# Layer boundaries rebuilt tile by tile, the pooling stage turned into matmuls with small tables, and earlier loads of the next stage's panels

**Profile.** The page is one execution under the profiler, slowest core; times in us unless marked ns, Lnnn a source line. Parts: engine busy times, 40 slices in busy tenths (PEclk is TensorE's granted clock), DMA queues, the critical chain, the costliest instruction groups (busy, mean ns, idle before and its releaser), DMA issues. The chain is left out here.

```text
span 1511.7 us, 18113 instructions
## 1 busy us (share of the span) xinstructions
PE 1421.4 (94%) x6557; PEld 734.8 (49%) x6557; DVE 773.6 (51%) x1909; ACT 326.8 (22%) x731; POOL 88.3 (6%) x97
## 2 busy tenths in 40 slices
PE   6998998999779999899999999999999998999996
PEld 3334535444345443466666666445443445554442
DVE  1245204654667544676666666216554475146546
ACT  1105304111333101421111111013111305241111
POOL 0000011000210001000000000000001010110002
PEclk9999999999999999999999999999999998999998
DMA  9979957899896998845555555247998921038995
GB/s 380 406 303 372 421 230 320 350 424 421 340 380 270 423 422 344 290 140 180 177 171 173 170 174 204 100 179 302 423 423 347 390 108 63 9 158 337 423 423 222
DMA packets 124341, 430.56 MB, mean 285 GB/s; under 512 B 7424, under 2 KB 63584, under 8 KB 86752
## 3 DMA queue, kind: packets, MB, share of 16 engines
q1 hardware_dynamic: 108880, 390.64, 66.3%
q10 hardware_dynamic: 11920, 26.24, 4.5%
q0 software_dynamic: 3456, 12.58, 2.4%
HBM read 407.90 MB, written 21.53 MB: 284 GB/s over the span
## 5 line engine op out<-in xcount | busy, mean ns | idle before, releaser
L1031 PE MATMUL bank<-gate_up_weights,hT_gathered 128*64 128x512 f32 (+1 forms) x1280 | 253.7, 593 | 0.0
L864 PE MATMUL bank<-panel,hT 128*128 128x512 f32 x384 | 168.0, 597 | 3.3 <-DMA panel<-in_ret_w_in 2.4
L1031 PEld LDWEIGHTS bank<-gate_up_weights,hT_gathered 128*64 128x64 f32 (+1 forms) x1280 | 81.1, 132 | 164.6 <-issue 164.6
L1045 PE MATMUL bank<-down_weights,actT 128*64 128x512 f32 (+1 forms) x640 | 138.5, 603 | 2.5 <-ACT actT L2258 2.5
L1485 DVE SCALAR_TENSOR_TENSOR ada_sums<-panel,cond_columns,ada_sums 128x384 f32<-128x384 f32 x224 | 121.2, 610 | 0.0
L864 PEld LDWEIGHTS bank<-panel,hT 128*128 128x128 f32 x384 | 73.4, 192 | 92.8 <-issue 88.5
L675 PE MATMUL bank<-panel,hT 128*128 128x512 f32 x240 | 105.1, 595 | 1.8 <-ACT hT L2039 1.8
L675 PE MATMUL bank<-panel,oT 128*128 128x512 f32 x192 | 84.3, 595 | 1.3 <-ACT oT L2162 1.3
L1016 PE MATMUL bank<-h_hi,P 128*128 128x512 f32 x192 | 81.6, 425 | 0.0
L2245 ACT ACTIVATE silu<-bank 128x256 f32<-128x256 f32 x36 | 13.9, 385 | 290.1 <-PE bank L1031 290.1
L1317 DVE TENSOR_TENSOR residual_term<-bank,mixer_gate 128x512 f32<-128x512 f32 x24 | 16.4, 691 | 116.5 <-PE bank L675 71.0
(11 more groups left out here) (351 smaller groups left out, 1964.6 us busy)
## 6 DMA issues: line engine op xcount, KB each, us to landing
gate_up_weights<-in_gate_up_halves SPq DMA_DIRECT2D x144, 1024.0 KB, 13.8
down_weights<-in_down_rows SPq DMA_DIRECT2D x72, 1024.0 KB, 13.7
panel<-in_ada_panels SPq DMA_DIRECT2D x54, 1024.0 KB
panel<-in_w_ada SPq DMA_DIRECT2D x16, 1536.0 KB
ada_panel_third<-in_ada_panels SPq DMA_DIRECT2D x18, 1024.0 KB
y_by_slot<-y_rows ACTq DMA_DIRECT2D x32, 512.0 KB, 8.2
panel<-in_ret_w_in SPq DMA_DIRECT2D x16, 1024.0 KB
panel<-in_attn_w_qkv SPq DMA_DIRECT2D x5, 2048.0 KB
```

The costliest lines, as they stand in the source:

```text
L864: last = PE.matmul(ps[t][:], hT[:, k, t * 128:(t + 1) * 128], panel[f % 2][:, k, :], start=k == 0, stop=k == KD - 1)
L1031: last = PE.matmul(ps[2][width * s:width * s + width, :], hg[:, j, k, width * s:width * s + width], gu_ring[w][:, 2 * k // KD, :, k % (KD ...
L1045: last = PE.matmul(ps[6 + half][width * s:width * s + width, :], actT[:, c, width * s:width * s + width], dn_ring[w][:, c, half * 512:half ...
```

**Old kernel.**

| | before |
|---|---|
| time, median of 3 runs | 1513.16 us (1509.03 to 1514.37) |
| the profiled execution's own time | 1513.5 us |
| its span in the trace | 1511.7 us |
| TensorE matmul busy | 1421.4 us (94%) |
| VectorE busy | 773.6 us (51%) |
| ScalarE busy | 326.8 us (22%) |
| GpSimd busy | 88.3 us (6%) |
| moved by DMA | 430.56 MB, mean 285 GB/s |

**Task.**

```python
def _pool_mixer(h, w, scale):
    ...
    for gi, win in enumerate(POOL_WINDOWS):          # 2, 4, 8, 16
        start = jnp.clip(t - win // 2, 0, L)
        end = jnp.clip(t + win - win // 2, 0, L)
        mean = (cs[end] - cs[start]) / (end - start)
        outs.append((mean - hf[..., lo:hi]).astype(h.dtype) @ w[gi])
    return jnp.concatenate(outs, axis=-1) * scale

for i in range(DEPTH):
    hp = _modulate(_rmsnorm(xp, norm1[i]), mp[0], mp[1])     # h * (1 + scale) + shift
    yp = mixer(hp)                                           # attention, pooling or retention
    xp = xp + mp[2] * yp
    hp = _modulate(_rmsnorm(xp, norm2[i]), mp[3], mp[4])
    xp = xp + mp[5] * _moe(hp, ...)                          # the same for the latent tokens xs
y_prompt, y_sample = _rmsnorm(xp, norm_f), _rmsnorm(xs, norm_f)
```

**Patch.** The pooling stage's window means minus the token are now a matrix product: a host-made table `k_pool` (per window 2 x 136 columns, with `REACH` = 8 and `SPAN` = 128 + 8) is multiplied from the normalised tokens on TensorE, in place of the transposes; VectorE and ScalarE only scale the result out of PSUM. VectorE's `pool` is gone. The five late products, the gate broadcasts and `pe_static_columns(5)` are set in another order around it. At all four layer ends VectorE finishes tile 0 (units, mean square) before the takes of tile 1, and so on tile by tile, and the gathers' destination buffers and waits differ. SyncE loads the next stage's first panels once the ninth row's gate/up products are done; the wait on `quads_done` stands behind these loads.

```diff
+        lo, hi = np.clip(s - win // 2, 0, n), np.clip(s + win - win // 2, 0, n)
+        inside = (s[:, None] >= lo[None, :]) & (s[:, None] < hi[None, :])
+        return inside * (np.float32(1) / (hi - lo).astype(np.float32)) - np.eye(n, dtype=np.float32)
+    pool = [np.concatenate([less_mean(DEC, w)[0:128, 0:SPAN], less_mean(DEC, w)[128:, DEC - SPAN:]], axis=1) for w in WINDOWS]
+    return {"k_base": base, "k_ret": ret, "k_rope": rope,
+            "k_pool": np.ascontiguousarray(np.stack(pool, axis=1)).astype(np.float32)}
...
     tmp_row = tmp[:].rearrange("p a n -> p (a n)")
-    ytok = [tmp_row, ybuf[:, 1, :], hgt[:], hg_rows[:, 1, :], tmp_row, hg_rows[:, 0, :]]
...
             if l:
                 sp.wait_ge(sem("row_gateup"), ROWS * l)
-                sp.wait_ge(sem("quads_done"), l)
                 if l % 3 == 2:
                     for s in (f, f + 1):
                         sp.wait_ge(*released(s - 2))
                         load_panel(sp, s, ret_qkv_source(0) if s == f else ret_gate_source(0))
-                else:
+                elif l % 3 == 0:
                     for s in range(f, f + min(n, 2)):
                         load_next(s)
             if l % 3 == 2:
                 for j in range(2):
                     load_ret_ada(l + 1, j, j)
+                sp.wait_ge(sem("quads_done"), l)
                 sp.wait_ge(sem("unit_sum"), 2 * TILES * (l - 1) + 2)
                 load_gates(l)
                 with sp.Fori(0, RH - 1) as h:
                 elif l == 1:
                     for idx in range(WOVEN, STATIC_ADA):
                         load_late(idx)
+                        if idx == WOVEN + 1:
+                            load_next(f)
                     last_late = {LATE[(idx - 2) % 3]: idx + 1 for idx in range(STATIC_ADA - 3, STATIC_ADA)}
                     load_row(sp, l, 0, 0, 1, tuple((sem("ada_product"), last_late[s]) for s in GU_OF[0]))
+                    sp.wait_ge(sem("quads_done"), l)
                     load_row_down(sp, l, 0, 0, 1)
                 else:
+                    sp.wait_ge(sem("quads_done"), l)
                     sp.wait_ge(sem("unit_sum"), 2 * TILES * (l - 1) + 2)
                     load_gates(l)
...
+    POOL_BANKS = (2, 3, 6, 5)
+    def pe_pool_turn(pe, l, t):
+        n = 2 * l
+        xs = x_scaled(n, t)
+        if t == 1:
+            pe.wait_ge(sem("moe_added"), TILES * l)
+        for half, scaled in enumerate(("xs_dve", "xs_act")):
+            pe.wait_ge(sem(scaled), TILES * n + t + 1)
+            for k in range(4 * half, 4 * half + 4):
+                lhs, g = xs[:, k * 128:(k + 1) * 128], k // 2
+                if t == 0:
+                    for lo, at in ((0, 0), (64, SPAN + REACH + 64)):
+                        last = PE.matmul(ps[half][:, k % 4 * 128 + lo:k % 4 * 128 + lo + 64], lhs, pool_m[:, g, at:at + 64],
+                                         start=True, stop=True)
+                    if k % 4 == 3:
+                        last.then_inc(sem("hT_ps"), 1)
+                elif t == 1:
+                    PE.matmul(ps[POOL_BANKS[g]][:, k % 2 * DEC:k % 2 * DEC + SPAN], lhs, pool_m[:, g, 0:SPAN],
+                              start=k % 2 == 0, stop=False)
+                else:
+                    for lo, hi in ((0, 2 * REACH), (2 * REACH, SPAN)):
+                        last = PE.matmul(ps[POOL_BANKS[g]][:, k % 2 * DEC + DEC - SPAN + lo:k % 2 * DEC + DEC - SPAN + hi], lhs,
+                                         pool_m[:, g, SPAN + lo:SPAN + hi], start=False, stop=k % 2 == 1 and hi == SPAN)
+                    if k % 2 == 1:
+                        last.then_inc(sem("hT_ps"), 1)
     def pe_pool(pe, l):
-        f = first_panel["mix", l]
-        pe_turn(pe, 2 * l, 1)
-        pe_turn(pe, 2 * l, 2)
-        for t in range(TILES):
-            pe_hT(pe, 2 * l, t)
+        f, n = first_panel["mix", l], 2 * l
+        pe.wait_ge(sem("table_landed"), 16)
+        pe_pool_turn(pe, l, 0)
+        pe_pool_turn(pe, l, 1)
+        pe_static_product(pe, WOVEN)
         pe.wait_ge(sem("mods_ready"), l + 3)
-        for idx in range(WOVEN, STATIC_ADA):
-            pe_static_product(pe, idx)
-            if idx == WOVEN + 1:
-                pe_gate_bc(pe, 2 * l, 2, (0, 1, 2, 3))
-            elif idx == STATIC_ADA - 2:
-                for i in range(4):
-                    pe.wait_ge(sem("gate_bc"), 8 * l + i + 1)
-                    pe_broadcast(i, 5, i // 2, i % 2).then_inc(sem("gate_ps"), 1)
+        pe.wait_ge(sem("hT_dve"), TILES * n + 1)
+        pe.wait_ge(sem("hT_act"), TILES * n + 1)
+        for i, bank in enumerate((0, 1, 4)):
+            pe_broadcast(bank, 2, i // 2, i % 2).then_inc(sem("gate_ps"), 1)
+        pe_pool_turn(pe, l, 2)
+        pe.wait_ge(sem("gate_bc"), 8 * l + 1)
+        pe_broadcast(0, 2, 1, 1).then_inc(sem("gate_ps"), 1)
+        pe_static_product(pe, WOVEN + 1)
         panel_landed(pe, f)
         for half in range(2):
-            if half == 1:
-                pe_static_columns(pe, 5)
             if half == 0:
+                pe.wait_ge(sem("gate_bc"), 8 * l + 4)
+                pe.wait_ge(sem("hT_dve"), TILES * (n + 1))
+            else:
+                pe.wait_ge(sem("hT_act"), TILES * (n + 1))
+                for i in range(4):
+                    pe_broadcast((6, 3, 4, 5)[i], 5, i // 2, i % 2).then_inc(sem("gate_ps"), 1)
+                for idx in range(WOVEN + 2, STATIC_ADA):
+                    pe_static_product(pe, idx)
                 pe.wait_ge(sem("gate_bc"), 8 * (l + 1))
-            pe.wait_ge(sem("pool_u"), 2 * half + 2)
             for t in range(TILES):
                 for g in range(2):
                     for c in range(2):
                         q = 2 * (2 * half + g) + c
                         last = PE.matmul(ps[3 * half + t][:, g * 256:(g + 1) * 256],
-                                         uT[:, q, POFF[t]:POFF[t] + 128], panel[f % 2][:, q, 0:256],
+                                         hT[:, q, t * 128:(t + 1) * 128], panel[f % 2][:, q, 0:256],
                                          start=c == 0, stop=c == 1)
                 last.then_inc(sem("proj_done"), 1)
+        pe_static_columns(pe, 5)
         pe_turn(pe, 2 * l + 1, 0)
...
+            n = 2 * l
+            dve.wait_ge(sem("hT_ps"), 2 * TILES * n + 1)
+            for k in range(4):
+                last = V.tensor_scalar(hT_out(k, 0), ps[0][:, k * 128:(k + 1) * 128], mod_col(1, k, 0), None, ALU.mult)
+            last.then_inc(sem("hT_dve"), 1)
+        def pool_latent(l):
+            n = 2 * l
+            for g in range(2):
+                dve.wait_ge(sem("hT_ps"), 2 * TILES * n + 3 + g)
+                for k in range(2 * g, 2 * g + 2):
+                    last = V.tensor_scalar(hT[:, k, SEQ:T], ps[POOL_BANKS[g]][:, k % 2 * DEC:k % 2 * DEC + DEC], mod_col(1, k, 1), None,
+                                           ALU.mult)
+                last.then_inc(sem("hT_dve"), 1)
         def residual(l):
...
-        def pool(l):
-            dve.wait_ge(sem("cleared"), 2)
-            dve.wait_ge(sem("hT_dve"), 3 * (2 * l + 1))
-            dve.wait_ge(sem("hT_act"), 3 * (2 * l + 1))
-            dve.wait_ge(sem("table_landed"), 16)
-            for g, win in enumerate(WINDOWS):
-                src = hp[:, 2 * g:2 * g + 2, :]
-                bufs, m, lo, hi = (win_a, win_b), 1, 0, PW
-                while m < win:
-                    a, b = (1, 0) if m == 1 else (m // 2, m // 2)
-                    lo, hi = lo + a, hi - b
-                    dst = bufs[0][:]
-                    step(V.tensor_tensor(dst[:, :, lo:hi], src[:, :, lo - a:hi - a], src[:, :, lo + b:hi + b], ALU.add))
-                    src, bufs, m = dst, bufs[::-1], 2 * m
-                dst = bufs[0][:]
-                step(V.tensor_tensor(dst[:, :, PAD:PW - PAD], src[:, :, PAD:PW - PAD],
-                                     icnt[:, g:g + 1, PAD:PW - PAD].broadcast_to([128, 2, PW - 2 * PAD]), ALU.mult))
-                V.tensor_tensor(uT[:, 2 * g:2 * g + 2, PAD:PW - PAD], dst[:, :, PAD:PW - PAD],
-                                hp[:, 2 * g:2 * g + 2, PAD:PW - PAD], ALU.subtract).then_inc(sem("pool_u"), 1)
-                dve.wait_ge(sem("pool_u"), g + 1)
...
                 V.tensor_tensor(ybuf[:, 0, o], ps[6 + half][:], grow[:, o], ALU.mult).then_inc(sem("row_y"), 1)
-            take(l, 2)
-            take(l, 3)
         def take(l, i):
             t, a = divmod(i, 2)
+            dve.wait_ge(sem("y_used"), 2 * TILES * l + i)
             dve.wait_ge(sem(f"y_gathered{i}"), 16 * (l + 1))
             V.scalar_tensor_tensor(x[:, t, :], ytok[i], rt[:, 403 + 3 * a + t:404 + 3 * a + t], x[:, t, :],
                                    ALU.mult, ALU.add).then_inc(sem("y_used"), 1)
-            dve.wait_ge(sem("y_used"), 2 * TILES * l + i + 1)
         def add_units(t, half):
...
+            dve.wait_ge(sem("y_used"), 2 * (TILES * l + t) + 2)
```

(151 more changed lines are left out.)

8 lines of the change are left out of this document (3 added, 5 removed).

**Forecast.** TensorE was taken to bound the program, chained at layer ends through VectorE, ScalarE, GpSimd and the gathers. Sum: 1513.2 - 7.5 (pooling stage) - 2 (layer 2) + 1 (layer 3) + 1.5 (end) = 1506.2 us; range 1498 to 1514.

**Effect.** Change in run time: +1.0%.

| | before | changed |
|---|---|---|
| time, median | 1512.19 us (1509.03 to 1514.37, 4 runs) | 1528.16 us (1526.15 to 1530.6, 4 runs) |
| ratio to before | | 1.0102, 95% interval 1.0081 to 1.0122 |
| the profiled execution's span | 1511.7 us | 1527.1 us |
| TensorE matmul busy | 1421.4 us | 1429.6 us |
| VectorE busy | 773.6 us | 754.0 us |

The kernel became 1.0% slower. VectorE does 19.6 us less work, and nothing of it shows in the time.

The account below looks back on a forecast made before the run.

Parts of the forecast that it names:

- the way to end slower: At three boundaries, early panels run against tile 0's gathers, each some microseconds slower; with tile 2's lost overlap, possibly 1516 us.
- tile 0 is ready about 3 us earlier, since two takes leave its path: Pooling stage: tile 0 about 3 us earlier, while tiles 1 and 2 are ready later than before.
- The new order, forecast to cost 1 us at layer 3 and 1.5 us at the end: Layer 3: 1 us lost to a wait between turns; the end: 1.5 us lost to VectorE waiting before a take.
- The pooling stage, forecast 7.5 us shorter: Pooling stage, 41.0 us before: expected to end about 7.5 us earlier.
- the panels must come earlier too: Pooling stage: removing VectorE's sums alone is not enough; panels must also come earlier, here by about 6 us.
- The 36 to 37 us for TensorE's work: Pooling stage: late products, pool products, broadcasts and columns, and 40 new two-pass matmuls take TensorE 36 to 37 us.
- small gaps: Pooling stage: tiles 1 and 2, ready later than before, open small gaps on TensorE; no size given.
- The 11 us for the table products: Pooling stage: 40 new matmuls of two passes each, at 0.136 us per small matmul, take 11 us.
- Layer 2, forecast 2 us gained: Layer 2's start: the 2.44 us panel wait and the slow matmuls behind it go; about 2 us remain as gain.
- Layer 3, forecast 1 us lost: Layer 3's start: tile 0 gains 1 us, but tile 2 stands behind tile 1's evacuation; 1 us lost.
- The end, forecast 1.5 us lost: At the end: VectorE waits for ScalarE's square of tile 0 (1.06 us) and mean square before the next take; 1.5 us lost.

**Why the prediction was wrong.**

The forecast was 1506 us; the measured time is 1528.16 us against 1512.19 before. In what follows, the mark is the start of the ninth row's down products, which every layer has at its end; a place "behind the mark" is counted from it, and a stretch runs from one layer's mark to the next one's, so that it holds one layer boundary. "The early loads" are SyncE's loads of the next stage's panels, moved ahead of the ninth row's end; "the new order" is the tile-by-tile order of takes, units, gathers and evacuations. The stretches in the profiled execution of each kernel, in us:

| | with the pooling stage | with layer 2's start | with layer 3's start | the end |
|---|---|---|---|---|
| before | 206.3 | 567.5 | 321.9 | 23.1 |
| only the pooling stage changed | 202.4 | 567.6 | 322.7 | 22.6 |
| and the new order | 203.3 | 570.6 | 323.2 | 27.0 |
| and the early loads (the changed kernel) | 209.2 | 570.7 | 326.8 | 25.6 |
| before, with the early loads alone | 212.8 | 567.4 | 327.3 | 23.3 |

Each row is one execution. At the end no panels are left to load, so the early loads change nothing there, and yet the two rows with the new order differ by 1.4 us: a difference of that size says nothing.

**The main cause: the early panels slow the gathers.** The forecast's sum left the gathers at their old speed, that is, it priced the early loads' effect on them at nothing. That the two would run against each other stood only as the way to end slower, at 1516 us. It is what happened, at a larger size. With the loads put back behind the ninth row the kernel took 1518.05 us, 10.1 less than the changed one; with the loads moved early in the otherwise unchanged kernel it took 1526.48 against 1513.11, 13.4 more. In 4 us at the first boundary, while the second gather was under way, the gathers moved 1.25 MB with 91.5% of the engines' time before, and 0.38 MB with 23.4% after; in the next 4 us they had 35.4%. The second take then starts 7.8 us behind the mark instead of 4.5, and with it the second half of the ninth row's results, the scatter and tile 0.

In those next 4 us the gathers sent 154 packets and the loads 150, and as the loads' packets are larger (7.2 KB against 3.7 KB, MB over packets), the loads took 64.5% of the time. That the engines divide themselves between queues in this way is also what the Trainium skill says: on the page "DMA: Bandwidth & Descriptors", section "Queues, rings and completion order", each engine takes packets in turn from the queues that have work. By that rule the counts are about equal while both have work, and there the trace agrees. In the 4 us ahead of them it was 100 packets of the gathers against 168, so the gathers got less than every second packet, and why is not shown.

**The step that failed first: "tile 0 is ready about 3 us earlier, since two takes leave its path".** It was 3.5 us later behind the mark (17.67 against 14.18). With the early loads undone it was 13.05, 1.1 us earlier than before, so 4.6 of the 6.5 us between forecast and trace go with the early loads. The rest lies largely on GpSimd. The forecast looked at VectorE's program and not at GpSimd's, where the sixth gather now waits for the third take and stands ahead of tile 0's root: in the changed kernel the mean square was ready at 408.68 and the root started at 411.12. With that gather freed as well, and no early loads, tile 0 was at 11.68, 2.5 us earlier than before. So taking two takes off tile 0's path does gain time, and what the forecast's path left out is the gather's speed and GpSimd's own order.

**The new order, forecast to cost 1 us at layer 3 and 1.5 us at the end.** It costs more: without the early loads, the kernel with the new order is 7.7 us slower than the one with the old (1518.05 against 1510.4). Freeing the sixth gather brought about 4 us (3.6 by the medians, 4.1 against before in each one's own set), and putting tile 1's evacuation back another 4.3. With both, the kernel took 1510.11 us, 3.5 under before in its set, so these two account for about the whole price.

**The pooling stage, forecast 7.5 us shorter.** The stretch with it grew by 2.9 us. Alone, without early loads and new order, it shortened the stretch by 3.9 us and the kernel by 2.7 us (1510.4 against 1513.11, ratio 0.9979, interval 0.996 to 0.9998). So the mechanism is right and about half as large, and "the panels must come earlier too" is wrong: this gain came without them. The 36 to 37 us for TensorE's work was close: in that kernel it is 37.5 us from the first table product to the end of the second pool product. The term that was missing is tile 0's: it is at 14.60 us behind the mark there, not 3 us earlier. In the changed kernel the same work takes 41.2 us, as the forecast's "small gaps" have one of 6.07 us, in which tile 1's product waits for tile 2's units; with the early loads undone it is 4.35. The 11 us for the table products met the 11.5 measured in part by luck: all were priced at 0.136 us, while the 64 narrow ones took 0.12 each and the 16 with 136 columns 0.25.

**Layer 2, forecast 2 us gained.** The wait of 2.44 us for the panel and the slow first projection did go, yet the stretch grew by 3.2 us. With the early loads alone it was unchanged, 567.4 against 567.5 us, so the late gathers cost about that gain; the rest is the order: with the early loads undone it was 570.6.

**Layer 3, forecast 1 us lost.** The mechanism was seen: tile 2's rows stand behind the evacuation of tile 1, a hole of 2.23 us between two turns that had none. It was priced at a net 1 us; the stretch grew by 4.9 us. Most of that is the gathers: 5.3 us with the early loads alone, 3.6 on top of the new order. Without the early loads the stretch grew by 1.3 us, near the forecast. Putting the evacuation back, at both boundaries, brought 4.3 us; at each, the time from tile 1's turn to the next projection fell from 5.0 to 2.8 us.

**The end, forecast 1.5 us lost.** 2.5 us in the two profiles; over all executions profiled, the five kernels with the new order need 25.1 to 28.1 us there and the three with the old one 22.6 to 23.3, so the order does cost here. The mean square's wait of 1.22 us is there as said. The sixth gather is issued 11.1 us behind the mark instead of 4.1, but nothing shows that this costs time at the end: in the two kernels that freed it, the stretch was 28.1 and 25.1 us.

The steps between the four kernels are -2.7 for the pooling stage, +7.7 for the order and +10.1 for the loads on top, 15.1 us of 16.0; the kernel before differs by the other 0.9 us between the two sets of runs (1512.19 and 1513.11). Another order of the steps would share it out otherwise, as the loads cost 13.4 us alone.

**What to carry to other kernels.**

Before a load is moved earlier, look at what the DMA queues carry in the time it moves into: here a saved wait of 2.44 us was bought with gathers that got a quarter to a third of the engines' time while they were the chain's next link. When one engine's order is changed, read the other engines' programs for waits on it: on GpSimd, tile 0's root stood behind the sixth gather and started 2.4 us after its mean square was ready. And two orders that look better by tile can still split a run of another engine: the two turns on TensorE had been together for free.

**What the runs showed of the hardware.**

TensorE's scatter of the ninth row's results, behind an idle, ran at a lower clock: at the first layer boundary of the changed kernel the granted clock was 1.00 over 398 to 402 us and 0.66 over 402 to 412 us (a mix of the 2.4 GHz and the 1.2 GHz level), after an idle of 3.01 and one of 1.99 us, and ten matmuls took 7.31 us; in the kernel before it was 0.92 over 400 to 410 us, and they took 4.56. So a late operand was paid for twice. The windows of the changed kernel (stretch: length, busy and instructions of each engine, granted clock, DMA share, GB/s):

```profile
402.00:412.00 10.00, 7.77 (x12) 2.90 (x10) 4.79 (x7) 1.41 (x3) 1.53 (x2) 0.66 1.02 403
```

Ahead of the scatter, TensorE also idled up to 3.01 us at this boundary with nothing in the profile to wait for (issue), after the test for further expert rows; before, 0.61 us there. The queues that carry instructions moved one packet each in 397 to 401 us, among the gathers and loads. That the instructions came late for the same reason as the gathers fits, but it wasn't tried, and early loads can't be all of it: the kernel with only the pooling stage changed idles 3.36 us there at layer 2's start, and the one with the early loads undone 3.00. Both times the twelve matmuls behind took 7.08 us; at the first boundary of the kernel with only the pooling stage changed, behind an idle of 1.08 us, they took 5.39. What this costs the whole program was not measured by itself.
